# Differential layer: memory units first, gate pieces spread over the attention units, gates by tanh

### Which function is being tuned?

```python
q, k, v, qm, gate = jnp.split(h @ a_w_in[l], [DIFF_W, 2 * DIFF_W, 3 * DIFF_W, 3 * DIFF_W + MEM_W], axis=-1)
q = apply_partial_rope(rms_norm_2(q.reshape(B, S, 2, DIFF_HEADS, HEAD_DIM), a_q_norm[l]), cos, sin)
k = apply_partial_rope(rms_norm_2(k.reshape(B, S, 2, DIFF_HEADS, HEAD_DIM), a_k_norm[l]), cos, sin)
...
# 6 heads, 2 causal score maps each: w = softmax(s0) - lam * softmax(s1); o = w @ v
o = diff_attention(q, k, v, lam).transpose(0, 2, 1, 3)
o = (rms_norm_2(o, a_subln[l]) * (1.0 - lambda_init)).reshape(B, S, DIFF_W)
# 4 heads of attention over 256 memory tokens
om = memory_attention(qm, mem, i, mem_norm, mem_w_kv, mem_q_norm, mem_k_norm)
y = jnp.concatenate([o, om], axis=-1) * jax.nn.silu(gate)
x = x + y @ a_w_out[l]
```

### What was edited?

The 16 memory units come first, and the first differential unit carries the two waits (rotated q and k, values evacuated) that stood in front of all units. Four pieces run ahead instead of six, and the other 60 are spread evenly over the units and one step more. Each gate tile is finished on its own: silu(x) is computed as 0.5 x (tanh(0.5 x) + 1), with the factor 0.5 moved into the products of the next stage, and one table set with exp and tanh serves the whole attention. At the start of the stage the first Square moves ahead of the first weight copies.

```diff
@@ -777,6 +777,7 @@
 ALL = slice(0, P)
 NORM_BANK = 7
 EXP_LN = "natural_log_exp_and_others"
+EXP_TANH = "exp_and_others"
 
 
 def norm_square(chip, act, i, src, sq):
@@ -1672,6 +1673,7 @@
     def __init__(self, pairs, keys, values, rows, cols, mask=None, first=False, last=False, dst=None, lam=None, scale=1.0):
         self.pairs, self.keys, self.values, self.rows, self.cols = pairs, keys, values, rows, cols
         self.mask, self.first, self.last, self.dst, self.lam, self.scale = mask, first, last, dst, lam, scale
+        self.needs = ()
 
 
 class Attention:
@@ -1707,6 +1709,8 @@
                 meanwhile.tensor(pe, i)
             if i < n:
                 u = self.units[i]
+                for name, count in u.needs:
+                    pe.wait_ge(chip.sem(name), count)
                 masked = self.negated and u.mask is not None
                 banks = [self.scores.fill(pe) for _ in u.pairs]
                 for bank, (q, k) in zip(banks, u.pairs):
@@ -2520,7 +2524,7 @@
 
 
 V_STEPS = (2, 1, 2, 1, 2) * 3
-AHEAD = 6
+AHEAD = 4
 OUT_DIFF = (32, 33, 34, 35, 54, 55, 18, 19)
 
 
@@ -2537,17 +2541,18 @@
                 pairs.append((chip.t(LQ + 3 * c + h // 2)[rows, t * P:keys], chip.t(LK + 3 * c + h // 2)[rows, 0:keys]))
             units.append(Unit(pairs, keys, (lambda b, h=h: VT[:, b, h * P:(h + 1) * P]), ALL, slice(t * P, keys), mask=chip.causal_b,
                               first=t == 0, last=t == TT - 1, dst=chip.t(OUT_DIFF[h]), lam=chip.stat[:, 42:43]))
-    return units + memory_units(chip, lambda i: chip.t(OUT_DIFF[6 + i]))
+    units[0].needs = (("q_ready", 12), ("dense_used", 6))
+    return memory_units(chip, lambda i: chip.t(OUT_DIFF[6 + i])) + units
 
 
 class Pace:
 
 
-    def __init__(self, steps, **does):
-        self.steps, self.does = steps, does
+    def __init__(self, steps, over, **does):
+        self.steps, self.over, self.does = steps, over, does
 
     def made(self, i):
-        return min(self.steps, AHEAD + 2 * (i + 1))
+        return min(self.steps, AHEAD + (self.steps - AHEAD) * (i + 1) // self.over)
 
     def tensor(self, pe, i):
         self.does["tensor"](self.made(i) - self.made(i - 1))
@@ -2578,7 +2583,6 @@
     split = Split(chip, stream, u0, u1, pairs_of(chip.t_r, LSPLIT, 4))
     v_chunks = 3 * 4
     v_made = [sum(V_STEPS[:i]) for i in range(n + 2)]
-    HALF = GATE // 2
     chip.T = Banks(chip.psum[2:3], chip.sem("t_ready"), chip.sem("t_used"))
     chip.O = Banks(chip.psum[6:7], chip.sem("o_ready"), chip.sem("o_used"))
     attn = Attention(chip, diff_units(chip), chip.psum[3:6] + chip.psum[7:8], LCOS, chip.stat, negated=True)
@@ -2615,9 +2619,8 @@
                     pe.wait_ge(chip.sem("kn_ready"), i)
                     pe.matmul(chip.V.fill(pe), chip.c("ropep"), x, start=True, stop=True).then_inc(chip.sem("v_ready"), 1)
             run(g_walk, AHEAD)
-            pe.wait_ge(chip.sem("q_ready"), n - 3)
-            pe.wait_ge(chip.sem("dense_used"), 6)
-            attn.tensor(pe, Pace(GATE * KD, tensor=lambda count: run(g_walk, count)))
+            pe.wait_ge(chip.sem("v_used"), n - 3)
+            attn.tensor(pe, Pace(GATE * KD, len(attn.units) + 1, tensor=lambda count: run(g_walk, count)))
 
         @block.scalar
         def _(act):
@@ -2628,18 +2631,15 @@
                 for g in range(gates.done, steps // KD):
                     dense_evac(chip, act, [(ACT.Copy, 1.0, chip.t(LG8 + g), ALL)])
                     gates.done = g + 1
-                    if g % HALF == HALF - 1:
-                        act.wait_ge(chip.sem("dense_used"), 6 + g + 1)
-                        for j in range(g - HALF + 1, g + 1):
-                            if j >= 2:
-                                act.wait_ge(chip.sem("gate_ready"), j - 1)
-                            a(act.activation(sig[j % 2], chip.t(LG8 + j), ACT.Sigmoid), chip.sem("sig_ready"))
-                        act.preload_act_table_set(EXP_LN)
+                    act.wait_ge(chip.sem("dense_used"), 6 + g + 1)
+                    if g >= 2:
+                        act.wait_ge(chip.sem("gate_ready"), g - 1)
+                    a(act.activation(sig[g % 2], chip.t(LG8 + g), ACT.Tanh, scale=0.5), chip.sem("sig_ready"))
 
             gates.done = 0
             act.preload_act_table_set(EXP_LN)
+            a(act.activation(sq[0], items[0][0], ACT.Square), chip.sem("sq_ready"))
             split.scalar(act, u0 - 1)
-            a(act.activation(sq[0], items[0][0], ACT.Square), chip.sem("sq_ready"))
             for i in range(n):
                 if i >= 2:
                     act.wait_ge(chip.sem("kn_ready"), i - 1)
@@ -2651,7 +2651,8 @@
                     for half in ("", "b"):
                         empty_values(chip, act, VT, f"v{i // 5}{half}")
             split.scalar_chunks(act, ready_chunks(0))
-            attn.scalar(act, a, Pace(GATE * KD, scalar=gates))
+            act.preload_act_table_set(EXP_TANH)
+            attn.scalar(act, a, Pace(GATE * KD, len(attn.units) + 1, scalar=gates))
 
         @block.vector
         def _(vec):
@@ -2662,10 +2663,8 @@
                 split.vector_chunks(vec, ready_chunks(steps))
                 for g in range(gates.done, steps // KD):
                     gates.done = g + 1
-                    if g % HALF == HALF - 1:
-                        for j in range(g - HALF + 1, g + 1):
-                            vec.wait_ge(chip.sem("sig_ready"), j + 1)
-                            v(tt(chip.t(LG8 + j), chip.t(LG8 + j), sig[j % 2], ALU.mult), chip.sem("gate_ready"))
+                    vec.wait_ge(chip.sem("sig_ready"), g + 1)
+                    v(stt(chip.t(LG8 + g), sig[g % 2], 1.0, chip.t(LG8 + g), ALU.add, ALU.mult), chip.sem("gate_ready"))
 
             gates.done = 0
             v(ts(neg_q, chip.s("q_g"), -HEAD ** -0.5, None, ALU.mult))
@@ -2684,7 +2683,7 @@
                     v(tt(x, x, chip.t(LCOS), ALU.mult))
                     v(tt(x, x, TMP, ALU.add), chip.sem("q_ready"))
             split.vector_chunks(vec, ready_chunks(0))
-            attn.vector(vec, v, Pace(GATE * KD, vector=gates))
+            attn.vector(vec, v, Pace(GATE * KD, len(attn.units) + 1, vector=gates))
     chip.finish()
 
 
@@ -2920,7 +2919,9 @@
                     if h < nn:
                         vec.wait_ge(chip.sem("rstd_ready"), h + 1)
                         v(stt(x, x, chip.s("subln"), r[h % 2], ALU.mult, ALU.mult), chip.sem("kn_ready"))
-                        v(stt(chip.o(h), x, 1.0 - LAMBDA_INIT, chip.t(LG8 + h), ALU.mult, ALU.mult), chip.sem("prod_ready"))
+                        v(stt(chip.o(h), x, 0.5 * (1.0 - LAMBDA_INIT), chip.t(LG8 + h), ALU.mult, ALU.mult), chip.sem("prod_ready"))
+                    elif diff:
+                        v(stt(chip.o(h), x, 0.5, chip.t(LG8 + h), ALU.mult, ALU.mult), chip.sem("prod_ready"))
                     else:
                         v(tt(chip.o(h), x, chip.t(LG8 + h), ALU.mult), chip.sem("prod_ready"))
                 if h == 1:
```

### What does the profiler show before the change?

One profiled execution on the slowest core, in us unless ns is written; L12 is line 12 of the kernel. 1 busy time (PEld: TensorE's weight loads), 2 busy tenths in 40 slices (PEclk: granted clock), 3 DMA queues, 4 the chain that ended last, 5 costly groups with the idle time before them and its releaser, 6 DMA issues. The chain is left out here.

```text
span 2587.3 us, 35637 instructions
## 1 busy us (share of the span) xinstructions
PE 2338.3 (90%) x14396; PEld 1590.2 (61%) x14396; DVE 1119.4 (43%) x2014; ACT 997.6 (39%) x1789; POOL 21.0 (1%) x20
## 2 busy tenths in 40 slices
PE   6998788899999989888888999997989978999898
PEld 4664343378888666444444888884866636886455
DVE  4532334555552364232255555424327644423344
ACT  4412324444442342222334444423345554324463
POOL 0000001000000000000010000000000000000000
PEclk8999988999999999998899999998999969999799
DMA  4011100022222121110001222222221102222000
GB/s 175 34 35 50 50 18 33 33 98 86 94 98 98 65 68 34 34 50 33 34 33 49 98 98 85 94 82 88 83 81 50 34 17 82 79 70 97 1 1 33
DMA packets 23783, 159.84 MB, mean 62 GB/s; under 512 B 2881, under 2 KB 3521, under 8 KB 4801
## 3 DMA queue, kind: packets, MB, share of 16 engines
q1 hardware_dynamic: 23616, 157.53, 17.5%
HBM read 155.43 MB, written 2.10 MB: 61 GB/s over the span
## 5 line engine op out<-in xcount | busy, mean ns | idle before, releaser
L652 DVE TENSOR_TENSOR arena_r<-ring,arena_r 128x512 fp32r<-128x512 f32 x424 | 290.4, 692 | 556.5 <-ACT arena_r L643 556.1
L643 ACT ACTIVATE arena_r<-ring 128x512 fp32r<-128x512 f32 x424 | 264.6, 631 | 610.9 <-PE banks L698 569.2
L696 PE MATMUL banks<-oT_r,arena_r 128*128 128x512 f32 x1008 | 408.0, 405 | 26.8 <-DVE hT_r L683 17.3
L698 PE MATMUL banks<-oT_r,arena_r 128*128 128x512 f32 x1008 | 401.7, 399 | 0.0
L697 PE MATMUL banks<-hT_r,arena_r 128*128 128x512 f32 x928 | 371.2, 400 | 0.0
L722 PE MATMUL banks<-hT,ring 128*128 128x512 f32 (+1 forms) x576 | 285.1, 631 | 20.9 <-DVE hT L863 20.9
L696 PE MATMUL banks<-arena_r,arena_r 128*128 128x512 f32 x592 | 243.5, 411 | 21.6 <-DVE arena_r L683 10.7
L696 PEld LDWEIGHTS banks<-oT_r,arena_r 128*128 128x128 f32 x1008 | 190.8, 189 | 81.2 <-DVE hT_r L683 37.2
L697 PE MATMUL banks<-arena_r,arena_r 128*128 128x512 f32 x608 | 239.2, 393 | 0.0
L698 PE MATMUL banks<-arena_r,arena_r 128*128 128x512 f32 x592 | 233.9, 395 | 0.0
L698 PEld LDWEIGHTS banks<-oT_r,arena_r 128*128 128x128 f32 x1008 | 191.4, 190 | 46.5
(11 more groups left out here) (375 smaller groups left out, 3017.9 us busy)
## 6 DMA issues: line engine op xcount, KB each, us to landing
ring<-weights SPq DMA_DIRECT2D x142, 1024.0 KB, 4.9
xT<-x_features SPq DMA_DIRECT2D x2, 1024.0 KB, 6.2
arena<-memory SPq DMA_DIRECT2D x2, 1024.0 KB, 5.0
y_features<-xT SPq DMA_DIRECT2D x8, 256.0 KB, 2.0
const<-constants SPq DMA_DIRECT2D x1, 1088.0 KB, 8.4
const<-constants SPq DMA_DIRECT2D x1, 512.0 KB, 9.2
arena<-positions SPq DMA_DIRECT2D x1, 256.0 KB, 5.4
small<-late_vectors SPq DMA_DIRECT2D x1, 151.5 KB, 5.6
```

The costliest lines, as they stand in the source:

```text
L643: act.activation(hi, self.stream.block(b, n), ACT.Copy).then_inc(self.chip.sem("hi_ready"), 1)
L652: vec.tensor_tensor(lo[:, 0:n * P], self.stream.block(b, n), hi[:, 0:n * P].bitcast(F32), ALU.subtract).then_inc(self.chip.sem("lo_ready"), 1)
L696: pe.matmul(out, w_hi, hi, start=k == 0, stop=False)
L698: ins = pe.matmul(out, w_lo, hi, start=False, stop=k == nk - 1)
```

### What were the times without the change?

| what | before |
|---|---|
| time, median of 3 (lowest to highest) | 2589.95 us (2586.68 to 2591.05) |
| profiled execution | 2589.47 us, span 2587.3 us, mean granted clock 0.942 |
| PE busy over the span | 2338.3 us (90%) |
| VectorE (DVE), ScalarE (ACT) busy | 1119.4 us (43%), 997.6 us (39%) |
| first activation of the stage's own work (the table load) | 1903.96 us |
| first scores of the attention | 1975.71 us |
| copy of the last attention output begins | 2110.56 us |

### Faster or slower?

The edit hardly moved the run time (-0.4%).

The changed kernel takes 2579.56 us (median of 6 runs, 2577.07 to 2582.45) against 2591.09 us before (6 runs): a ratio of 0.996, 95% interval 0.995 to 0.997, or 11.5 us less. The forecast was 23.6 us less.

What follows compares the result with a forecast made beforehand. TensorE's order of work was taken to set the pace. Savings of 16, 5.1, 3.9, 2.5 and 2.1 us, together 29.6, less 3 for the drain and 3 for stalls, net 23.6: 2566 us, range 2556 to 2579.

Steps and rivals of the forecast that it cites:

- PE fed to the end keeps its clock; the sigmoid batches and their table switches vanish: Attention stage: spread pieces keep PE's clock; without sigmoid batches a 5.1 us wait, 3.9 us idle and 2.5 us slow clock go.
- The memory part at half clock becomes half as long, 16 us saved: Memory units without gate pieces, 32 us at clock 0.50: with pieces among them about 16 us, saving 16.
- The first Square ahead of the weight copies saves 2.1 us: Stage start: PE waits 9.70 us for the Square, delayed by four weight copies (2.19 us); moving it saves about 2.1 us.
- The drain on 512-key units costs an estimated 3 us: Stage end: draining on 512-key units of two score maps instead of 256-key units of one costs an estimated 3 us.
- Spread gate products cause small stalls of about 3 us: Differential groups with some six pieces: VectorE needs an estimated 10 us out of 11.3, so small stalls cost about 3 us.
- The rival, half clock among the differential units: Differential groups bound by VectorE's chain; three of six at half clock add some 34 us, leaving about 2599; chance slower 0.04.

### Why was the prediction wrong?

The main cause of the measured outcome: TensorE's clock stays at 1.00 where 32 us ran at 0.50 and 16 us at 0.79; but the change puts each gate product (VectorE's last step for a gate tile) into VectorE's stream ahead of the next unit's minima, which ScalarE's exponentials need, and there the product waits for a tanh that ScalarE has not yet made. With nothing changed but the place of these eight products, one unit later, the stage went from 195.89 to 188.63 us and the kernel from 2579.6 to 2571.2 us. The direction was forecast rightly, the size was not: 11.5 us measured, 23.6 forecast.

- **PE fed to the end keeps its clock; the sigmoid batches and their table switches vanish.** Both came: the clock was 1.00 from the first gate piece to the last, 123 us. The Trainium skill (ScalarE: Activation LUTs, "Table sets: the hidden batching unit") has exp and tanh in one set; the trace agrees, with one table load of 1.28 us ahead of the attention and none in it. Whether the pieces kept the clock or the vanished wait of 5.09 us did is not shown: no run had memory units without pieces and without that wait. Before the change such units read 1.00 just ahead of the wait and 0.50 behind it; and with two pieces to each unit until used up, the last ten differential units had no pieces and still read 1.00 up to the drain.
- **The memory part at half clock becomes half as long, 16 us saved.** Somewhat too much. Before, memory units without pieces followed each other every 2.82 us at half clock and every 1.57 us at full clock; the 32 us thus shrink to some 17.8. Also, a memory unit takes 2.47 us with one piece and 3.17 us with two: 0.70 for a piece and 0.2 once for mixing them in. Some 12 more steps have pieces now, 2.4 us. These two sums, 4.2 us, are worked out from rows, not measured in a run of their own; they are about the 4.5 us of the miss in the stage (23.6 forecast, 19.1 with the products moved) that moving the products leaves over.

The timeline of the kernel before, each row the scores of one memory unit, first at full and then at half clock:

```profile
2069.07 0.70 PE L1713 MATMUL banks<-arena 64*128 64x256 f32 x2
...
2070.64 0.70 PE L1713 MATMUL banks<-arena 64*128 64x256 f32 x2
...
2082.45 1.22 PE L1713 MATMUL banks<-arena 64*128 64x256 f32 x2
...
2085.27 1.22 PE L1713 MATMUL banks<-arena 64*128 64x256 f32 x2
```

The same in the timeline of the changed kernel, with one piece in the first step and two in the second:

```profile
1984.14 0.70 PE L1717 MATMUL banks<-arena 64*128 64x256 f32 x2
...
1986.61 0.70 PE L1717 MATMUL banks<-arena 64*128 64x256 f32 x2
...
1989.78 0.70 PE L1717 MATMUL banks<-arena 64*128 64x256 f32 x2
```

- **The first Square ahead of the weight copies saves 2.1 us.** Right: the first matmul came 1.97 us after the stage's table load instead of 4.06.
- **The drain on 512-key units costs an estimated 3 us.** About right in size: with the differential units first again the stage was 3.0 us shorter, and its drain took 6.0 us instead of 9.4. But the product had a share in it: with the product one unit later, the drain on 512-key units took 7.2 us at clock 1.00, where the changed kernel's read 0.83.
- **Spread gate products cause small stalls of about 3 us.** This is the step that failed. It counted VectorE's work (10 us in a group of 11.3) and took what was left as slack. It did not ask where in VectorE's order the product stands and what it waits for. Groups in the middle took 12.5 to 13.0 us, with 11.8 us of PE's own work. Finishing the gates tile by tile cost 8.2 us of the stage (187.68 us with tanh and product left out), 7.3 of them by the product's place. With the product moved, 2.4 us of stalls are left among the differential units; with the 7.3 that makes 9.7 us where 3 had been set. Tanh itself, kept without the product, cost 0.2 us, no more than a like stretch varied by. The Trainium skill (Perfetto Trace Analysis, "Tensor Engine Instruction (MATMUL, LD_WEIGHTS)") says that ScalarE and VectorE are strict first in, first out; the trace agrees: VectorE waited 1.53 us for one product's tanh, and scores that became ready meanwhile were taken only behind the product.
- **The rival, half clock among the differential units.** It did not come: PE had gaps there of up to 1.71 us, and the clock read 1.00. (By its own terms, 34 us on 2566, it would have left 2600 us, not 2599.)
- **A theory that fell afterwards.** That too few pieces were left to cover VectorE's chain looked plausible in the trace. With two pieces to each differential unit again, groups of four took 14.5 us from the third on, instead of 12.5 to 13.0, and PE was idle 8.5 us instead of 6.5 among them. What the place of the product does shows here too: in that run it always fell in front of a 128-key unit's minima; with the same eight pieces in a group and the product in front of a 384-key unit's minima, groups took 12.8 to 13.3 us.
- **The order and the spread together.** Either alone, with tanh, kept the memory units at clock 1.00 and left the stage shorter: 192.86 us for the stage with the pieces spread in the old order, 193.47 with the memory units in front and two pieces to a unit until used up, 195.89 with both. How much of that remains with the product moved was not run.

Open: the rest of the program after the stage took 475.65 us before and 478.98 us after, and between 473.3 and 479.0 us in the other kernels with the same code. In the stretch that varied most, the last layer's preparing stage with its memory attention, the granted clock went along with it (96.45 us at 0.84, 100.25 us at 0.80); what sets it there was not tried.

### What carries over to other kernels?

When work of a side path is spread into an in-order stream, ask for every handoff what stands behind it: an instruction that waits for another engine holds up all that follows it (here scores ready at about 2076.4 us were taken at 2078.17, behind a product that waited for its tanh). Give the consumer a place one step behind its producer; here that kept all the work and took 7.3 us off the stage. Sums of busy time can't show this, but the waits of the engine that is not the bottleneck can.

### What did the runs show of the hardware that was not expected?

Before the change, after a 5.09 us wait, TensorE ran 32 us of back-to-back memory units at clock 0.50 (1.2 GHz) although the records show it busy for 31.99 of them; it did not come back to 1.00 (2.4 GHz) in that stretch. With gate pieces between the same memory units, and no such wait ahead of them, the clock stayed at 1.00 for all of them, in front (45.92 us) as well as at the end of the stage (49.40 us with the drain).

A table switch showed only its load, 1.28 us: in the second sigmoid batch before the change the load started 0.01 us after the activation ahead of it ended, and the first sigmoid 0.02 us after the load.
